# Block branch issued inside the input projection, eight prompt units ahead of the sample loop, three per sample instead of four

**Trace summary.** The page is one execution under the profiler, slowest core; times in us unless marked ns, Lnnn a source line. Parts: engine busy times, 40 slices in busy tenths (PEclk is TensorE's granted clock), DMA queues, the critical chain, the costliest instruction groups (busy, mean ns, idle before and its releaser), DMA issues.

```text
span 1335.5 us, 29518 instructions
## 1 busy us (share of the span) xinstructions
PE 1262.6 (95%) x11653; PEld 1151.2 (86%) x11653; DVE 777.1 (58%) x1306; ACT 612.5 (46%) x995; POOL 304.5 (23%) x296
## 2 busy tenths in 40 slices
PE   6989999999999989999989999896799999999995
PEld 5989999999999979999946666695799999999994
DVE  4555366546635593434446666646766666666657
ACT  4565167427726753232135565414654444444434
POOL 1000000000000002000135344002565555555531
PEclk9989999999999999999979999897799999999998
DMA  4788166326616532313268675025133333333311
GB/s 143 210 215 207 49 183 205 106 86 196 208 55 202 169 93 65 68 48 96 82 221 259 206 248 175 17 81 183 49 126 111 112 109 112 111 111 108 98 32 68
DMA packets 193333, 174.25 MB, mean 130 GB/s; under 512 B 22595, under 2 KB 183538, under 8 KB 192820
## 3 DMA queue, kind: packets, MB, share of 16 engines
q1 hardware_dynamic: 187060, 155.64, 39.4%
q0 software_dynamic: 6144, 16.79, 3.7%
HBM read 168.44 MB, written 8.10 MB: 132 GB/s over the span
## 4 chain that ended last, share of the span: by engine, by line
PE 83%; DVE 8%; issue 3%; ACT 3%; DMA 2%; SPq 1%; POOL 0%; POOLq 0%; DVEq 0%; ACTq 0%
PE ps L867 31%; PE ps L1048 17%; PE ps L923 9%; PE ps L997 8%; PE ps L893 3%; PE ps L1360 2%; DMA landing<-in_cache_cmp_kv_dram 1%; PE ps L1331 1%; PE ps L1396 1%; PE ps L1376 1%; PE ps L1445 1%; PE ps L1318 1%; PE ps L1009 1%; PE ps L1387 1%; DVE cb L2552 1%
## 5 line engine op out<-in xcount | busy, mean ns | idle before, releaser
L867 PE MATMUL ps<-xh,ghi 128*128 128x272 f32 x1168 | 244.9, 291 | 2.6 <-DVE glo L1938 1.6
L867 PE MATMUL ps<-xl,ghi 128*128 128x272 f32 x1168 | 242.0, 289 | 0.0
L867 PE MATMUL ps<-xh,glo 128*128 128x272 f32 x1168 | 241.8, 288 | 0.0
L2013 DVE SCALAR_TENSOR_TENSOR x<-ps,x 128x544 f32<-128x544 f32 x176 | 127.3, 724 | 124.0 <-PE ps L923 122.8
L867 PEld LDWEIGHTS ps<-xh,ghi 128*128 128x128 f32 x1168 | 183.8, 189 | 5.1 <-DVE glo L1938 2.1
L867 PEld LDWEIGHTS ps<-xh,glo 128*128 128x128 f32 x1168 | 184.0, 189 | 0.0
L867 PEld LDWEIGHTS ps<-xl,ghi 128*128 128x128 f32 x1168 | 183.9, 189 | 0.0
L1938 DVE TENSOR_TENSOR glo<-graw,ghi 128x1024 fp32r<-128x1024 f32 x73 | 89.3, 1224 | 101.2 <-ACT ghi L1497 99.0
L1544 ACT ACTIVATE perm<-landing 128x1024 f32<-128x1024 f32 x64 | 136.0, 2125 | 26.0 <-DMA landing<-in_cache_cmp_kv_dram 25.6
L460 POOL DMA_DIRECT2D page<-in_cache_sel_kv_dram x128 | 69.8, 546 | 222.2 <-issue 217.7
L1048 PE MATMUL ps<-bh,ahi 128*128 128x272 f32 x352 | 105.5, 300 | 12.1 <-DVE bl L2256 9.4
(11 more groups left out here) (405 smaller groups left out, 2708.3 us busy)
## 6 DMA issues: line engine op xcount, KB each, us to landing
landing<-in_cache_cmp_kv_dram SPq DMA_DIRECT2D x256, 128.0 KB, 2.4
page<-in_cache_sel_kv_dram SPq DMA_DIRECT2D x128, 128.0 KB, 5.0
page<-in_cache_sel_kv_dram POOLq DMA_DIRECT2D x128, 128.0 KB, 5.3
graw<-in_ffa_gate_dram SPq DMA_DIRECT2D x22, 512.0 KB, 4.8
graw<-in_ffa_up_dram SPq DMA_DIRECT2D x22, 512.0 KB, 4.1
draw<-in_ffa_down_dram SPq DMA_DIRECT2D x88, 128.0 KB, 2.6
graw<-in_w_in_dram SPq DMA_DIRECT2D x44, 256.0 KB, 3.4
raw_gate<-in_ffb_gate_dram SPq DMA_DIRECT2D x11, 1024.0 KB, 5.4
```

The lines of the kernel that those rows point to most:

```text
L867: last = nc.tensor.matmul(out[:, h, 0:HALF], a[:, k, :], b[:, k, h * HALF:(h + 1) * HALF], start=(k == 0 and a is hi and b is xhi), stop=( ...
L2013: dve.scalar_tensor_tensor(xt, ps[:, 4 + 2 * s:6 + 2 * s, 0:HALF], 0.5, xt, ALU.mult, ALU.add).then_inc(y_added[s], 1)
```

**Timings so far.**

| what | value |
|---|---|
| time, median of 3 | 1336.24 us (1331.59 to 1339.39) |
| profiled execution | 1337.09 us, its span 1335.5 us |
| TensorE busy | 1262.6 us (95% of the span) |
| VectorE busy | 777.1 us (58%) |
| ScalarE busy | 612.5 us (46%) |
| mean granted TensorE clock | 0.971 of full speed |
| DMA | 174.25 MB, mean 130 GB/s |

**Reference program.**

```python
def post_ln_layer(yp, ys):                    # for the prompt (512 tokens) and 8 samples of 4 tokens
    y = post_ln(y, 0.5 * swiglu(y, ffa...), ln1)
    y = post_ln(y, mix(y), ln2)
    y = post_ln(y, 0.5 * swiglu(y, ffb...), ln3)

def mix(h):
    cb, cc, ch, q, kv_cmp, kv_sel, kv_win, gates = project(h, w_in, b_in)
    y_conv = cb * short_conv(cc * ch)
    o_cmp, imp = cmp_attn(q, q_pos, compress(kv_cmp))     # softmax over compressed blocks
    idx = select_blocks(imp, ...)                          # 16 blocks
    o_sel = sel_attn(q, q_pos, gathered_blocks, idx)
    o_win = win_attn(q, k, v, q_pos, k_pos)                # window 512
    o = gates0 * o_cmp + gates1 * o_sel + gates2 * o_win
    return concatenate([o, y_conv]) @ w_out
```

**Change tried.** The steps of the block branch become functions that are called between the eight chunks of the products of projection tiles 14, 15, 16, 20, 21 and 22; their banks of PSUM are 6, 7, 1, and at the end 2 and 3, and the copy of the result by ScalarE is done in two halves. VectorE's and ScalarE's steps move with them. The first eight units of prompt attention are issued ahead of the sample loop, in four pairs of banks (in the loop there are two pairs); seven of them are ended before sample 0's first key transpose. The loop then has three units per sample. The two window loads are issued ahead of sample 0's pages.

```diff
 U = 2 * QT
 UNITS = R * U
+ALONE = 8
 
 
 def unit(u):
 
     return u // U, (3, 2, 0, 1)[u % 4], u % U // 4
+
+
+def unit_bank(u):
+
+    return (0, 6, 4, 2)[u % 4] if u < ALONE else 2 * (u % 2)
+
+
+def bank_freed_by(u):
+
+    if u < ALONE:
+        return u - 4
+    return max(v for v in range(u) if unit_bank(v) == unit_bank(u))
...
-            sp.wait_ge(w_used[0], USES["proj"][0] + NT // 2 + 1)
-            sample_loads(0, 0)
             sp.wait_ge(q["gates_in_psum"], 2)
             window_load(0, 0)
             window_load(1, 0)
+            sp.wait_ge(w_used[0], USES["proj"][0] + NT // 2 + 1)
+            sample_loads(0, 0)
             sp.wait_ge(q["conv_ready"], 4)
             sample_loads(1, 0)
...
-            def project(j, middle=None):
+            def project(j, *middle):
+                at = dict(middle)
...
-                        None if middle is None else lambda c: middle() if c == 4 else None).then_inc(w_used[s], 1)
+                        lambda c: at[c]() if c in at else None).then_inc(w_used[s], 1)
...
+            def block_scores():
+                pe.wait_ge(q["vbd_ready"], 1)
+                for g in range(G):
+                    for r in range(R):
+                        last = nc.tensor.matmul(ps[32 * r:32 * r + 32, 6 + g, :], kcp[:, g, :],
+                                                zr[:, r, 0:SEQ], start=True, stop=True)
+                last.then_inc(q["spt_in_psum"], 1)
...
+            def block_scores_turned():
+                pe.wait_ge(q["spt_by_act"], 1)
+                pe.wait_ge(q["spt_by_dve"], 1)
+                for g in range(G):
+                    for t in range(QT):
+                        last = nc.tensor.transpose(ps[:, 6 + g, t * 128:(t + 1) * 128], spt[:, g, t * 128:(t + 1) * 128],
+                                                   ident[:])
+                last.then_inc(q["sp_in_psum"], 1)
...
+            def sample_gates():
+                pe.wait_ge(q["ptp_ready"], 1)
+                for k in range(BR * R):
+                    last = nc.tensor.matmul(ps[:, 6, k * NS:(k + 1) * NS], gate_sel[k // 8][:, k % 8, :],
+                                            zr[0:BR * NH, G0, SEQ:T], start=True, stop=True)
+                last.then_inc(q["gates_in_psum"], 1)
...
+            def sample_block_values():
...
+                last.then_inc(q["ocs_in_psum"], 1)
+
+            def new_values():
+                pe.wait_ge(q["ctok_ready"], 1)
+                pe.wait_ge(q["pnewt_ready"], 1)
+                for k in range(4):
+                    last = nc.tensor.matmul(ps[:, 1, k * 128:(k + 1) * 128], pnt[:, k, :],
+                                            kvtok[0:NS, QT, 3 + 2 * (k // 2), :], start=True, stop=True)
...
+            def block_outputs(rs, bank0):
+                for r in rs:
+                    last = nc.tensor.matmul(ps[:, bank0 + r % 2, :], vbd[:, r, :, :].rearrange("p g d -> p (g d)"),
+                                            ptp[:].rearrange("p t c -> p (t c)"), start=True, stop=True)
+                last.then_inc(q["op_in_psum"], 1)
+
+            def after_tile_13():
+                block_values_spread()
+                new_probs_turned()
+
+            def sample_parts():
+                sample_gates()
+                sample_block_values()
+                new_values()
+
+            def high_outputs():
+                pe.wait_ge(q["ocs_ready"], 1)
+                pe.wait_ge(q["gates_ready"], 2)
+                block_outputs((2, 3), 6)
+
+            def low_outputs():
+                pe.wait_ge(z_out[1], NT // 2)
+                block_outputs((0, 1), 2)
...
-            project(12, gates_of_prompt)
-            project(13, selection_rows)
-            for j in range(14, 21):
+            project(12, (4, gates_of_prompt))
+            project(13, (4, selection_rows))
+            project(14, (2, after_tile_13), (7, block_scores))
+            project(15, (2, block_scores_turned))
+            project(16, (4, block_probs_turned))
+            for j in range(17, 20):
                 project(j)
-            conv_rows()
-            project(21)
-            project(22)
-
-            pe.wait_ge(q["gates_ready"], 1)
...
+            project(20, (3, conv_rows))
+            project(21, (2, sample_parts))
+            project(22, (1, high_outputs), (4, low_outputs))
...
             def scores_p(u):
                 r, t, br = unit(u)
                 pe.wait_ge(q["qs_ready"], r + 1)
-                if u >= 2:
-                    pe.wait_ge(q["o_added"], u - 1)
+                if u == 0:
+                    pe.wait_ge(q["onew_ready"], 1)
+                if u == 1:
+                    pe.wait_ge(q["op_ready"], 1)
+                if u == 2:
+                    pe.wait_ge(z_out[0], NT // 2 + 1)
+                if u == 3:
+                    pe.wait_ge(q["op_ready"], 2)
+                if bank_freed_by(u) >= 0:
+                    pe.wait_ge(q["o_added"], bank_freed_by(u) + 1)
...
                 if n == 0 and m == 0:
-                    pe.wait_ge(q["op_ready"], 1)
+                    pe.wait_ge(q["o_added"], ALONE - 1)
...
+            for u in range(4):
+                scores_p(u)
+            turned_p(0)
+            for u in range(1, ALONE - 1):
+                turned_p(u)
+                values_p(u - 1)
+                if u + 3 < ALONE:
+                    scores_p(u + 3)
+            values_p(ALONE - 2)
             keys_t(0, 0)
             keys_t(0, 1)
             for n in range(NB):
-                u = 4 * n
+                u = ALONE + 3 * n
                 keys_t(n, 2)
                 scores_p(u)
-                if n:
-                    turned_p(u - 1)
+                turned_p(u - 1)
                 keys_t(n, 3)
                 keys_t(n, 4)
-                if n:
-                    values_p(u - 1)
+                values_p(u - 1)
                 keys_t(n, 5)
                 keys_t(n, 6)
 
...
                 values_s(n)
-                scores_p(u + 3)
-                turned_p(u + 2)
                 if n + 1 < NB:
                     keys_t(n + 1, 0)
                     keys_t(n + 1, 1)
-                values_p(u + 2)
...
             act.wait_ge(q["spt_in_psum"], 1)
-            act.activation(spt[:, 0, :], ps[:, 2, :], ACT.Copy).then_inc(q["spt_by_act"], 1)
+            act.activation(spt[:, 0, :], ps[:, 6, :], ACT.Copy).then_inc(q["spt_by_act"], 1)
+            next_split(15)
             act.wait_ge(q["sp_shifted"], 1)
             act.activation(w_cmp, w_cmp, ACT.Exp).then_inc(q["ep_ready"], 1)
+            projected(15)
+            for j in range(16, NT - 1):
+                next_split(j)
+                projected(j)
+
             act.wait_ge(q["op_in_psum"], 1)
-            act.activation(po[:], ps[:, 4:8, :], ACT.Copy).then_inc(q["op_ready"], 1)
+            act.activation(po[:, 2:4, :], ps[:, 6:8, :], ACT.Copy).then_inc(q["op_ready"], 1)
+            projected(NT - 1)
+            act.wait_ge(q["op_in_psum"], 2)
+            act.activation(po[:, 0:2, :], ps[:, 2:4, :], ACT.Copy).then_inc(q["op_ready"], 1)
...
+            probs_p(0)
+            probs_p(1)
+            for u in range(2, ALONE):
+                copied_p(u - 2)
+                probs_p(u)
+            copied_p(ALONE - 2)
             act.wait_ge(q["state_stored"], 16 * (NB + 1))
             keys_s(0, 1)
             for n in range(NB):
-                u = 4 * n
-                if n:
-                    copied_p(u - 1)
+                u = ALONE + 3 * n
+                copied_p(u - 1)
...
 
-                copied_p(u + 2)
                 if n + 1 < NB:
                     keys_s(n + 1, 1)
-                probs_p(u + 3)
...
-            for j in range(14, NT - 1):
-                next_low(j)
-                if j >= 16 and j < 20:
-                    convolved(j - 16)
-                if j == 19:
-                    dve.engine_nop().then_inc(q["u_ready"], 1)
-                if j >= 20:
-                    mixed(j - 20)
-            mixed(2)
-            dve.wait_ge(q["ctok_in_psum"], 1)
-            dve.tensor_copy(ctok[:, 0, :], ps[0:NS, 0, :])
...
+            next_low(14)
+            spread_values()
+            next_low(15)
+            block_softmax()
+            next_low(16)
             dve.wait_ge(q["ptp_in_psum"], 1)
-            dve.tensor_copy(ptp[0:64].rearrange("p t c -> p (t c)"), ps[0:64, 5, :]).then_inc(q["ptp_ready"], 1)
+            dve.tensor_copy(ptp[0:64].rearrange("p t c -> p (t c)"), ps[0:64, 6, :]).then_inc(q["ptp_ready"], 1)
+            convolved(0)
+            for t in range(1, 4):
+                next_low(16 + t)
+                convolved(t)
+            dve.engine_nop().then_inc(q["u_ready"], 1)
+            next_low(20)
+            conv_states()
+            mixed(0)
+            next_low(21)
+            sample_parts()
+            for t in range(1, 4):
+                mixed(t)
...
+            prompt_queries(0)
+            for u in range(3):
```

(174 more changed lines are left out.)

3 lines of the change are left out of this document (removed).

**Forecast.** The prediction took TensorE to bound the kernel around the change. Its terms, -10 (tail) + 28 (units alone) - 14.5 (loop) - 4 (end), summed to -0.5 us; it forecast 1336 us, range 1327 to 1346.

**Effect.** New time over old: 1.0091, so slower.

The changed kernel takes 1346.33 us (median of 4 runs, 1344.57 to 1350.35) beside 1334.11 us before (median of 4 runs on the same chip): ratio 1.0091, 95% interval 1.0049 to 1.0132. It is slower by about 12 us, just outside the forecast's range, which ended at 1346. The profiled execution of the changed kernel took 1350.35 us, its span is 1348.6 us; it is the slowest of the four.

A forecast was written before the change was run, and what follows sets the result against it.

The forecast's parts named there:

- The loop gives back 17 us less 2 to 3 us of uncovered waits: Sample loop: eight fewer units at 2.4 us of TensorE shorten it about 17 us, less 2 to 3 us of waits: -14.5.
- The tail behind the projection gives back 10 us: Between last projection product and first key transpose: 22.5 us go, 12 or so of work enter the projection: -10 us.
- The stage of units takes 28 us: Ahead of the loop: 24 us for seven units, 2 for mixed rows and queries, 2 to 3 for the clock: +28 us.
- After the last sample 4 us come back: Behind the last sample: one turn and one value product remain instead of a whole unit: -4 us.
- The page loads still fit a shorter sample: Sample loop: page loads ebb 16 us after the buffer came free, so an 18 us sample still covers them.
- The strongest way to the other side: Stage of units alone: gaps between units hold the clock at its lower level, stage 36 us, time 1345 us.
- The forecast stages: Whole change: tail -10, units alone +28, loop -14.5, end -4, together -0.5 us.

**Why the prediction was wrong.**

The main cause of the measured outcome: the change leaves TensorE's work as it is and makes its idle time grow. Around the change it is idle for 31.1 us in place of 18.4 (+12.7), while it is busy for 288.9 us in place of 293.6; 9.1 us of the idle time came inside the sample loop, where with three units (pieces of prompt attention) per sample in place of four it waits more often for VectorE and ScalarE. Seven units in a stage of their own kept the first key transpose 27.5 us behind the projection, and the loop, relieved of 16.7 us of TensorE's work, became only 7.6 us shorter. With this part of the change alone, and the block branch (scores against the compressed blocks, softmax and outputs) in its old place behind the projection, the kernel took 1351.0 us beside 1335.1 before. With half as many units ahead of the loop, and the block branch inside the projection, it took 1342.0 us beside 1335.3.

Point by point:

- The loop gives back 17 us less 2 to 3 us of uncovered waits, so 14.5 us: this is the step that failed. The loop gave back 7.6 us. The first half was right (TensorE's busy time there fell by 16.7 us; seven units at 2.4 us, where the forecast wrote eight). The waits were 9.1 us, three to four times the allowance. The prediction took a unit's worth to be its time on TensorE, 2.4 us; taken out of a sample it was worth 1.0 us (20.6 to 19.6 us): it had in part been standing in places where TensorE would have waited for VectorE and ScalarE. Put back into the first four samples, a unit cost 1.45 us each. The waits name the chain: the turn (the transposes) of a unit's probabilities, nearly always of the one left over from the sample before, waits 7.6 us for VectorE's scaling where it waited 2.8, and 3.5 us for a unit's sum are new. With the turn put behind two more groups of key transposes the loop was 3.7 us shorter, and a wait for ScalarE's copy took the place of part of the old one; the other 5.9 us of added idle time were taken away by no run.
- The tail behind the projection gives back 10 us, since its 22.5 us go and some 12 us of work come into the projection. The cost was mis-sized: the projection grew by 15.5 us. 2.2 us of it are projection products at the lower clock (42 of them took 7.48 us where 5.27 is usual), and the 13.3 us that are left are the moved products and transposes.
- Nor could the whole tail be given back, which the forecast did not look at. With the block branch inside the projection and all units back in the loop, four per sample, TensorE stood still for 17.1 us until sample 0's pages had landed, and the kernel took 1346.1 us beside 1335.1. The chain in that gap is GpSimd issuing the page loads for 11.4 us and the last one landing for 5.6 us. The block branch had been running under these loads. The prediction priced its removal and the new stage separately, and did not ask what the time in front of the loop must be at least: 17 us. Three finished units fit there for nothing: with four ahead in place of eight, of which three are ended, the first key transpose came 17.4 us behind the projection. The next four are paid for.
- The stage of units takes 28 us: it took 27.5. Its parts were partly luck: 1.9 us for the queries was right, but the granted clock was low (0.77 and 0.78) only up to 687 us, while TensorE was busy for 5.5 us. That makes an estimate of 1.2 us for the clock, so of the 2 to 3 us allowed for it about half were in truth waits. What holds it, beyond that TensorE is idle for 8.4 us of it, is not settled: with VectorE taking the maxima one unit later it was 1 us longer, so nothing was gained by that order. Page loads are not it: with the block branch behind the projection the stage took 25.4 us with the DMA engines busy for a third of it, where it took 25.6 us from its first scores under the loads.
- After the last sample 4 us come back: 4.9 did. The page loads still fit a shorter sample: they did, no wait in the loop names one.
- The strongest way to the other side was said to be a clock held low by the gaps between units, with 1345 us. The time came out there by another way: the stage took 27.5 us and not 36, and the granted clock was 1.00 from 687 us to its end, in spite of its gaps.

The forecast stages summed to -0.5 us; the same stages measured +8.0 us. The trace shows another 5.6 us ahead of all that was changed on TensorE: the changed kernel's chain has "105.56 6.66 DMA landing<-in_cache_cmp_kv_dram", and the one before has no such piece at that place. The last compression group began at 561.25 us before and between 561.6 and 566.8 us in the six traces of changed kernels; the 566.8 is of the slowest run of the changed kernel. Five of the six are the same program up to there and differ by up to 5.2 us, so most of the 5.6 us can be variation between executions. Whether part of the 4 us by which the medians' difference (12.2) exceeds the 8.0 is due to the change is open.

**What to carry to other kernels.**

Work that is woven into another chain's gaps can be worth less than its own busy time when it is taken out (here 1.0 of 2.4 us): count the waits that it covered, by who released them. Before a stretch is cleared, ask what else ends at its border (here a load that starts where the stretch starts), since only the time beyond that can be saved. And a run of dependent units with few buffers should be only as long as the wait that it is to cover: here three units fitted under 17 us of loads, and seven did not.

**What the runs showed of the hardware.**

TensorE's clock fell where its busy row shows no gap. In the changed kernel's projection 24 products with 24 rows and 32 columns, then 16 and 8 other small ones, stand between two chunks of tile 21. By stretch, with the columns of the table of stretches above:

```profile
657.50:660.00 2.50, 2.50 (x24) 2.35 (x22) 1.22 (x1) 0.48 (x1) 0.00 (x0) 1.00 0.01 3
660.00:662.00 2.00, 2.00 (x25) 1.63 (x25) 0.98 (x2) 0.00 (x0) 0.00 (x0) 0.72 0.11 22
662.00:664.00 2.00, 2.00 (x9) 1.77 (x9) 0.69 (x2) 0.00 (x0) 0.00 (x0) 0.50 0.85 263
664.00:666.00 2.00, 2.00 (x11) 2.00 (x10) 0.64 (x2) 0.00 (x0) 0.00 (x0) 0.50 0.68 240
666.00:668.00 2.00, 2.00 (x12) 2.00 (x11) 0.00 (x0) 0.00 (x0) 0.00 (x0) 0.57 0.00 0
668.00:670.00 2.00, 2.00 (x18) 2.00 (x18) 0.00 (x0) 0.00 (x0) 0.00 (x0) 1.00 0.04 8
```

The PE row is full throughout, and still the granted clock went from 1.00 to 0.50, the lower of its two levels (1.2 of 2.4 GHz), and came back at about 667.5 us after full-size projection products had run. The pairs of 272-column products start 0.45 us apart at the lower level and 0.25 us apart at the upper. With the block branch alone moved, the same 42 products behind the small ones took 6.98 us, and with the turn moved 7.61 us, so the fall came again in other runs. A full row need not mean an array that is fed as densely: the 24 products take 2.79 us of it, 0.116 us for each with its 32 columns, where a pair of 272-column products takes 0.25 us. In the gap of 17.1 us in which TensorE did nothing, with the block branch alone moved, the mean granted clock was 0.56.

The Trainium skill, "TensorE: Matmul & The Clock Gate", Part 1 (The HAM clock gate), says that the gate passes either half or all of the pulses, depending on how busy the engine has been of late. The trace agrees on the two levels, and on the fall in the 17.1 us gap; it also has the fall above in a stretch whose PE row shows no idle time at all.
